# One core, a hybrid attention layer: the two maps of differential attention combined on VectorE

## Chip, cores and metric

One core of one Trainium2 chip runs the kernel. The metric is the device time of one execution in microseconds (us), lower is better. Short names of the engines: PE is TensorE, DVE VectorE, ACT ScalarE, POOL GpSimd, SP SyncE.

## The reference

One layer over 2048 rows of width 1024: a normalised projection, three groups of heads (stick-breaking attention, differential attention, attention into a memory), gates, and an output projection with a residual. The change touches the differential attention alone: 4 heads, each with two score maps of 32 dimensions, a causal mask by chunks of 64, and 64 values per row.

```python
sc = jnp.einsum('bqhmd,bkhmd->bhmqk', qb, k).astype(jnp.float32) * scale
allowed = key_chunk[None, :] <= q_chunk[:, None]
p = jax.nn.softmax(jnp.where(allowed, sc, -jnp.inf), axis=-1)
a = p[:, :, 0] - lam * p[:, :, 1]
return jnp.einsum('bhqk,bkhe->bqhe', a.astype(v.dtype), v)
...
return _rmsnorm(o, g_subln) * (1.0 - lambda_init)
```

All tensors are float32, and the result must be close to float32 arithmetic.

## The kernel before

Every engine runs a list of instructions written out by hand, in order; engines meet only by semaphores. The stages follow one another: projections, eight heads of stick-breaking attention, memory attention together with the projections of the differential heads, the differential stage (some 1386 to 1740 us of the profile), the output projection.

The differential stage has 32 slots. A head has 16 blocks of 128 query rows; a slot `s` takes a long one (block 15 - k) and a short one (block k), with k = s mod 8, so that each slot has 17 blocks of 128 keys. The names below are those of this document:

- S0 to S5, `df_scores`: scores in PSUM. S0 and S1 are map 0 of the long row block (the first 1024 keys, then (8 - k) x 128), S2 and S3 the same for map 1, S4 and S5 the short row block ((k + 1) x 128 keys) for both maps. Three pairs of PSUM banks are used in turn, so S(j + 3) waits for the exponential X(j).
- M0 to M5, `df_min` on VectorE: minimum of the negated scores of each row; after M1 and after M3 a small operation combines the two halves of the long row block.
- X0 to X5, `df_exp` on ScalarE: the exponential, with its row sum. X0 and X1 wait for the combined minimum after M1, X2 and X3 for that after M3, X4 and X5 for M4 and M5. Map 0 goes to `p1`, map 1 to `p2`.
- `df_stats` on VectorE: row sums, reciprocals, and the factor `-lambda * sum0 / sum1` of each row block. It waits for all six exponentials of its slot, and stands one slot later in the list.
- The difference `p1 + factor * p2`, in three parts (the first 1024 columns, the rest of the long row block, the short one), one slot later too: `df_weigh` (W0 to W2) scales `p2` on ScalarE, `df_difference` adds on GpSimd.
- T0 to T4, `df_turn` on TensorE, two slots later: 4, 4, 3, 3 and 3 blocks of `p1` are transposed into PSUM bank 6. E0 to E4, `df_evac`, move them to one of three parts of `at` in SBUF. There is one bank 6, so T(g) waits (`wait_evac`) for E(g - 1).
- V0 to V4, `df_values` on TensorE: products with the values. V(g) waits for E(g).
- For each pair of slots: `df_take` (ScalarE, moves the outputs), B, `df_turn_back` (TensorE, into bank 6), `df_rows` (VectorE, divides by the sum of map 0), `df_square`, `df_variance`, `df_root`, `df_norm`: the normalisation of the head's rows.

TensorE's list for a slot is S0 S1 T0 V4 S2 T1 V0 S3 T2 S4 V1 T3 V2 S5 T4 V3 (B), where the V4 is that of the slot before; the change leaves it as it is.

Of the kernel before, what the change touches and what calls it, by code (L numbers as in the profile page):

```python
# [47 lines left out]
HD = 64  # L48
# [64 lines left out]
def df_blocks(s, g):  # L113
# [6 lines left out]
EVAC_ACT = (0, 2, 4)  # L120


def evacs(G, on_act):

    return sum((g % N_GR in EVAC_ACT) == on_act for g in range(G))


OUT_ROWS = [row for k in range(SB // 2) for row in (SB - 1 - k, k)]
# [1 line left out]
def build(nc, x, mem, positions, w_wide, w_narrow, w_out, g_pre, g_post, g_mem, g_subln,  # L130
          df_lambda, const_sq, const_col, df_blocks_qk, out):
    ctx = ExitStack()
    with ctx:
# [3 lines left out]
        def sem(name):  # L137
            return ctx.enter_context(nc.semaphore(name))
# [22 lines left out]
        with ExitStack() as a:  # L161

            p2 = sb("p2", [P, 2, PAIR], F32, a)
# [101 lines left out]
            return psf[:, (j % 3) * KEYS:(j % 3 + 1) * KEYS]  # L265

        def df_stat(s, k, n=1):
            return small[:, 128 + 20 * (s % 3) + k:128 + 20 * (s % 3) + k + n]

        def df_rc(b):  # L270
            return small[:, 192 + 4 * (b % 3):196 + 4 * (b % 3)]

        def df_tmp(k, n):
            return small[:, 208 + k:208 + k + n]
# [7 lines left out]
        def col(k, u, n=1):  # L282
# [30 lines left out]
        df_p2s, df_a, df_t, df_at_a, df_at_d, df_o = (  # L313
            sem("df_" + n) for n in ("p2s", "a", "t", "at_a", "at_d", "o"))
# [268 lines left out]
        def _(pe):  # L583
# [249 lines left out]
                mm.then_inc(df_z, 1)  # L833

            def wait_evac(G):
                if G % N_GR in EVAC_ACT:
                    pe.wait_ge(df_at_a, evacs(G + 1, True))
                else:
                    pe.wait_ge(df_at_d, evacs(G + 1, False))
# [96 lines left out]
        def _(act):  # L936
# [247 lines left out]
                bias, total = df_stat(s, (4 if j < 4 else 6) + m), df_stat(s, (8, 9, 10, 11, 14, 15)[j])  # L1184
                nc.scalar.activation(dst, df_ps(j)[:, 0:keys], ACT.Exp, bias=bias, scale=-1.0, accum_out=total).then_inc(df_e, 1)  # L1185

            def df_weigh(s, part):
                if not 0 <= s < N_SL:
                    return
                h, big, small = df_pair(s)  # L1190
                first, end = ((0, KEYS), (KEYS, (big + 1) * P), ((big + 1) * P, PAIR))[part]
                act.wait_ge(df_kap, 2 * s + 1 + part // 2)
                x = p2[:, s % 2, first:end]
                nc.scalar.activation(x, x, ACT.Copy, scale=df_stat(s, (18, 18, 19)[part])).then_inc(df_p2s, 1)  # L1194

            def df_evac(s, g):
                if not 0 <= s < N_SL:
                    return
                G = s * N_GR + g
                w = GROUPS[g] * P  # L1200
                act.wait_ge(df_t, G + 1)
                if G >= 3:
                    act.wait_ge(df_o, G - 2)
                nc.scalar.activation(at[:, G % 3, 0:w], ps[:, 6, 0:w], ACT.Copy).then_inc(df_at_a, 1)

            def df_take(s):
                if s % 2 or not 0 <= s < N_SL:
# [7 lines left out]
            def df_square(s):  # L1215
                if s % 2 or not 0 <= s < N_SL:
                    return
                b = s // 2
                act.wait_ge(df_ob, b + 1)
                if b:  # L1220
                    act.wait_ge(df_ss, b)
                nc.scalar.activation(osq[:], osb[:, b % 2], ACT.Square).then_inc(df_sq, 1)
# [24 lines left out]
            for s in range(N_SL + 6):  # L1247
                df_evac(s - 2, 0)
                df_take(s - 4)
                df_exp(s, 0)  # L1250
                df_exp(s, 1)
                df_square(s - 5)
                df_weigh(s - 1, 0)
                df_evac(s - 2, 2)
                df_exp(s, 2)
                df_root(s - 5)
                df_exp(s, 3)
                df_exp(s, 4)
# [26 lines left out]
        def _(dve):  # L1285
# [282 lines left out]
            def df_stats(s):  # L1568
                if not 0 <= s < N_SL:
                    return  # L1570
                dve.wait_ge(df_e, (s + 1) * UNITS)
                n = 3 * s
                nc.vector.tensor_reduce(df_stat(s, 12, 2), df_stat(s, 8, 4).rearrange("p (m a) -> p m a", m=2), AXX, ALU.add).then_inc(df_st, 1)
                d = df_stat(s, 12, 4).rearrange("p (r m) -> p r m", r=2)
                if s % 2 == 0 and s >= 6:
                    dve.wait_ge(df_ob, s // 2 - 2)
                dve.wait_ge(df_st, n + 1)
                nc.vector.reciprocal(df_stat(s, 16, 2), d[:, :, 1]).then_inc(df_st, 1)
                nc.vector.reciprocal(df_rc(s // 2)[:, 2 * (s % 2):2 * (s % 2) + 2], d[:, :, 0]).then_inc(df_st, 1)
                dve.wait_ge(df_st, n + 2)  # L1580
                for r in range(2):
                    nc.vector.tensor_scalar(df_stat(s, 18 + r), df_stat(s, 16 + r), d[:, r, 0:1], minus_lam, ALU.mult, ALU.mult
                                            ).then_inc(df_kap, 1)

            def df_evac(s, g):
                if not 0 <= s < N_SL:
                    return
                G = s * N_GR + g
                w = GROUPS[g] * P
                dve.wait_ge(df_t, G + 1)  # L1590
                if G >= 3:
                    dve.wait_ge(df_o, G - 2)
                nc.vector.tensor_copy(at[:, G % 3, 0:w], ps[:, 6, 0:w]).then_inc(df_at_d, 1)
# [12 lines left out]
            def df_variance(s):
                if s % 2 or not 0 <= s < N_SL:
# [62 lines left out]
        def _(pool):  # L1670
# [35 lines left out]
            def df_difference(s):
                h, big, small_row = df_pair(s)
                for k, (first, end) in enumerate(((0, KEYS), (KEYS, (big + 1) * P), ((big + 1) * P, PAIR))):
                    a, x = p1[:, s % 3, first:end], p2[:, s % 2, first:end]
                    pool.wait_ge(df_p2s, 3 * s + k + 1)  # L1710
                    pool.sem_inc(pool_go, 1)
# [104 lines left out]
```

## Time and profile before

| | us |
|---|---|
| time, median of 3 runs (1940.18 to 1940.75) | 1940.71 |
| span of the profiled execution | 1935.0 |
| TensorE matmul busy | 1816.6 (94%) |
| VectorE busy | 1261.6 (65%) |
| ScalarE busy | 1072.6 (55%) |
| GpSimd busy | 607.1 (31%) |

The profile describes one execution; its span is from the first to the last instruction, and the 5.7 us by which the time of the runs is longer lie around it. The shares are means over stages that differ much. A timeline row gives the start in the span, the length, the engine, the line and the operation; a number in brackets is the time that the engine was idle ahead of it, with what it then waited for. Operations of one engine overlap a little, so from one start to the next is often less than the length of the first.

### The profile page before, as it was taken

Reading aid. Unit: us, or ns where it says so; the run is one execution under the profiler, and the core shown is the slowest. Engines: PE = TensorE matmul, PEld = TensorE weight load, DVE = VectorE, ACT = ScalarE, POOL = GpSimd, SP = SyncE. Lnnn points to the kernel's source line nnn. Section 1 sums busy time; section 2 is a strip of 40 time slices with the busy share of each in tenths; the row PEclk is TensorE's granted clock in tenths of the full one; section 3 lists DMA queues with packets and bytes.
Section 4 is the critical chain, followed back from the end, with each engine's and each line's share of the span. In section 5 each row is a group of like instructions: output and inputs, shape, how many; then the busy total and the mean of one; then the engine's idle time right before and its main releaser. Section 6 shows DMA issues by size and latency. Waiting matters only on the chain.

```text
span 1935.0 us, 34001 instructions
## 1 busy us (share of the span) xinstructions
PE 1816.6 (94%) x11424; PEld 1536.8 (79%) x11424; DVE 1261.6 (65%) x2639; ACT 1072.6 (55%) x2378; POOL 607.1 (31%) x563
## 2 busy tenths in 40 slices
PE   6999999899999999999999999999689999999998
PEld 5999999778787877777778787777467777778886
DVE  7704888577777777777777773534277777764553
ACT  6421112366666666766676753434289999972221
POOL 0000000044444444444444440101046767660000
PEclk9999999999999999999999989999689999999999
DMA  6423213200101010101010112413820404026532
GB/s 225 110 71 109 70 65 115 60 7 6 27 5 27 5 27 5 27 5 27 5 27 5 28 30 70 145 58 119 186 65 17 104 17 107 7 96 221 185 134 87
DMA packets 121905, 131.12 MB, mean 68 GB/s; under 512 B 82001, under 2 KB 94929, under 8 KB 120401
## 3 DMA queue, kind: packets, MB, share of 16 engines
q1 hardware_dynamic: 121184, 126.22, 22.6%
q0 software_dynamic: 624, 3.67, 0.8%
q8 instruction: 54, 0.88, 0.2%
q14 instruction: 43, 0.34, 0.1%
HBM read 87.92 MB, written 41.94 MB: 67 GB/s over the span
## 4 chain that ended last, share of the span: by engine, by line
PE 74%; DVE 9%; ACT 8%; issue 5%; POOL 3%; DMA 2%; SPq 0%; DVEq 0%; ACTq 0%; POOLq 0%
PE ps L699 9%; PE ps L685 6%; PE ps L653 6%; PE ps L654 5%; PE ps L655 5%; PE ps L636 4%; PE ps L638 4%; PE ps L637 4%; PE ps L901 3%; PE ps L903 3%; PE ps L902 3%; PE ps L673 3%; ACT p L1185 3%; PE ps L674 3%; PE ps L870 3%
## 5 line engine op out<-in xcount | busy, mean ns | idle before, releaser
L1682 POOL TENSOR_TENSOR ring_r<-ring,sp_hi 128x512 fp32r<-128x512 f32 (+1 forms) x320 | 359.9, 1125 | 434.2 <-DVE sp_hi L1444 434.2
L699 PEld LDWEIGHTS ps<-v,ring 128*128 128x128 f32 x2176 | 289.1, 195 | 62.5 <-issue 27.4
L699 PE MATMUL ps<-v,ring 128*128 128x65 f32 x2176 | 291.6, 274 | 20.1 <-ACT ring L1084 12.4
L1072 ACT ACTIVATE ring<-ps 128x512 f32<-128x512 f32 (+1 forms) x320 | 170.3, 532 | 216.3 <-PE ps L674 128.6
L1441 DVE SCALAR_TENSOR_TENSOR ring<-ring,ps 128x512 f32<-128x512 f32 (+1 forms) x320 | 191.7, 599 | 44.5 <-ACT ring L1077 41.8
L636 PE MATMUL ps<-w_hl,ht_hi 128*128 128x256 f32 x768 | 213.5, 278 | 0.7 <-DVE w_hl L1288 0.6
L637 PE MATMUL ps<-w_hl,ht_hi 128*128 128x256 f32 x768 | 213.2, 278 | 0.0
L638 PE MATMUL ps<-w_hl,ht_lo 128*128 128x256 f32 x768 | 213.2, 278 | 0.0
L1562 DVE TENSOR_REDUCE small<-ps 128x1 f32<-128x1024 f32 (+4 forms) x192 | 168.9, 906 | 61.0 <-PE ps L831 49.2
L653 PE MATMUL ps<-ht_hi,w_hl 128*128 128x512 f32 x448 | 199.4, 445 | 5.2 <-DVE sb_s L1471 4.3
L1712 POOL TENSOR_TENSOR p<-p 128x1024 f32<-128x1024 f32 (+4 forms) x96 | 165.2, 1733 | 117.1 <-ACT p L1194 117.1
L1084 ACT ACTIVATE ring<-ps 128x512 f32<-128x512 f32 (+1 forms) x320 | 170.2, 532 | 29.0 <-PE ps L685 27.5
L1185 ACT ACTIVATE p<-ps,small 128x1024 f32<-128x1024 f32 (+4 forms) x192 | 164.3, 862 | 36.1 <-DVE small L1566 35.7
L1077 ACT ACTIVATE ring<-ring 128x512 f32<-128x512 f32 (+1 forms) x320 | 180.9, 565 | 1.0
L654 PE MATMUL ps<-ht_lo,w_hl 128*128 128x512 f32 x448 | 179.5, 401 | 0.0
L655 PE MATMUL ps<-ht_hi,w_hl 128*128 128x512 f32 x448 | 179.0, 400 | 0.0
L1458 DVE SCALAR_TENSOR_TENSOR acc<-ps,acc 128x256 f32<-128x256 f32 (+3 forms) x288 | 108.2, 376 | 87.6 <-PE ps L699 82.5
L870 PE MATMUL ps<-at,v 128*64 128x128 f32 x1088 | 152.9, 280 | 0.0
L637 PEld LDWEIGHTS ps<-w_hl,ht_hi 128*128 128x128 f32 x768 | 145.2, 189 | 0.0
L636 PEld LDWEIGHTS ps<-w_hl,ht_hi 128*128 128x128 f32 x768 | 144.2, 188 | 1.2 <-DVE ring L1421 0.9
L685 PE MATMUL ps<-sp_hi,negtri 128*128 128x512 f32 (+1 forms) x320 | 130.7, 408 | 14.6 <-POOL ring_r L1682 14.5
L638 PEld LDWEIGHTS ps<-w_hl,ht_lo 128*128 128x128 f32 x768 | 144.2, 188 | 0.0
(200 smaller groups left out, 3800.1 us busy)
## 6 DMA issues: line engine op xcount, KB each, us to landing
xb<-in_x SPq DMA_DIRECT2D x16, 512.0 KB, 3.9
gate_scr<-ring SPq DMA_DIRECT2D x64, 128.0 KB, 1.8
cs<-rot_scr SPq DMA_DIRECT2D x32, 256.0 KB, 3.8
gb<-gate_scr SPq DMA_DIRECT2D x16, 512.0 KB, 3.8
yb<-y_scr SPq DMA_DIRECT2D x16, 512.0 KB, 4.6
xr<-in_x SPq DMA_DIRECT2D x16, 512.0 KB, 4.3
out_y<-ob SPq DMA_DIRECT2D x16, 512.0 KB, 2.9
w_raw<-in_w_narrow SPq DMA_DIRECT2D x15, 512.0 KB, 3.8
```

What stands on the lines that cost most here:

```text
L636: pe.matmul(dst, ht_hi[:, dc, s:s + P], w_hi(WIDE, dc), start=(dc == 0), stop=False)
L637: pe.matmul(dst, ht_hi[:, dc, s:s + P], w_lo(WIDE, dc), start=False, stop=False)
L638: mm = pe.matmul(dst, ht_lo[:, dc, s:s + P], w_hi(WIDE, dc), start=False, stop=(dc == DC - 1))
L653: pe.matmul(ps[:, bank, :], w_hi(NARROW, dc), ht_hi[:, dc, cols], start=(dc == 0), stop=False)
L654: pe.matmul(ps[:, bank, :], w_hi(NARROW, dc), ht_lo[:, dc, cols], start=False, stop=False)
L655: mm = pe.matmul(ps[:, bank, :], w_lo(NARROW, dc), ht_hi[:, dc, cols], start=False, stop=(dc == DC - 1))
L685: mm = pe.matmul(ps[:, Z_BANK[i % 5], j0 * P:TQ], negtri[:], part[:, i % 4, j0 * P:TQ], start=False, stop=True, skip_group_check=True)
L699: mm = pe.matmul(ps[:, 4 + i % 2, j * (HD + 1):(j + 1) * (HD + 1)], ring[:, 4 + i % 2, j * P:(j + 1) * P], v1[:, kb, :], start=True, stop= ...
L870: mm = pe.matmul(ps[0:HD, 7, o0:o0 + P], v, at[:, G % 3, n * P:(n + 1) * P], start=(kb == 0), stop=(kb == row))
L1185: nc.scalar.activation(dst, df_ps(j)[:, 0:keys], ACT.Exp, bias=bias, scale=-1.0, accum_out=total).then_inc(df_e, 1)
L1441: nc.vector.scalar_tensor_tensor(out=sp_, in0=sp_, scalar=Z_MAX, in1=ps[:, Z_BANK[i % 5], j0 * P:], op0=ALU.min, op1=ALU.max).then_inc(sb_ ...
L1682: nc.gpsimd.tensor_tensor(ring_r[:, i % 4, j0 * P:], ring[:, i % 4, j0 * P:], sp_hi[:, i % 4, j0 * P:].bitcast(F32), ALU.subtract).then_in ...
```

## The change

The difference becomes one VectorE operation for each part, `df_combine` (C0 to C2: `p1 = p2 * factor + p1`). W0 to W2 on ScalarE and the three additions on GpSimd are gone. All five moves E0 to E4 are on ScalarE (E1 and E3 were on VectorE). The square of the head's rows goes from ScalarE to GpSimd. In `df_stats` one reciprocal takes four columns and one operation makes both factors.

```diff
@@ ScalarE
-            def df_weigh(s, part):
...
-                act.wait_ge(df_kap, 2 * s + 1 + part // 2)
-                x = p2[:, s % 2, first:end]
-                nc.scalar.activation(x, x, ACT.Copy, scale=df_stat(s, (18, 18, 19)[part])).then_inc(df_p2s, 1)
...
                 df_exp(s, 1)
-                df_square(s - 5)
-                df_weigh(s - 1, 0)
+                df_evac(s - 2, 1)
+                df_exp(s, 2)
                 df_evac(s - 2, 2)
-                df_exp(s, 2)
                 df_root(s - 5)
                 df_exp(s, 3)
+                df_evac(s - 2, 3)
                 df_exp(s, 4)
                 df_evac(s - 2, 4)
-                df_weigh(s - 1, 1)
-                df_weigh(s - 1, 2)
                 df_exp(s, 5)
@@ VectorE
-                nc.vector.reciprocal(df_stat(s, 16, 2), d[:, :, 1]).then_inc(df_st, 1)
-                nc.vector.reciprocal(df_rc(s // 2)[:, 2 * (s % 2):2 * (s % 2) + 2], d[:, :, 0]).then_inc(df_st, 1)
...
+                nc.vector.reciprocal(df_inverse(s), df_stat(s, 12, 4)).then_inc(df_st, 1)
...
+            def df_combine(s, part):
...
+                a, x = p1[:, s % 3, first:end], p2[:, s % 2, first:end]
+                dve.wait_ge(df_kap, s + 1)
+                nc.vector.scalar_tensor_tensor(out=a, in0=x, scalar=df_stat(s, 16 + part // 2), in1=a,
+                                               op0=ALU.mult, op1=ALU.add).then_inc(df_a, 1)
...
                 df_stats(s - 1)
-                df_evac(s - 2, 1)
                 df_min(s, 2)
+                df_combine(s - 1, 0)
                 df_min(s, 3)
                 df_variance(s - 5)
                 df_min(s, 4)
-                df_evac(s - 2, 3)
+                df_combine(s - 1, 1)
                 df_min(s, 5)
+                df_combine(s - 1, 2)
                 df_rows(s - 4)
@@ GpSimd
-                    nc.gpsimd.tensor_tensor(a, a, x, ALU.add).then_inc(df_a, 1)
...
+                nc.gpsimd.tensor_tensor(osq[:], osb[:, b % 2], osb[:, b % 2], ALU.mult).then_inc(df_sq, 1)
```

ScalarE's list in one slot with k = 1, from E0 on, before. Line 1204 is a move E, 1185 an exponential, 1222 the square, 1194 the weighing, 1231 and 1233 the root:

```order
L1204 ACTIVATE at<-ps 128x512 [waits df_o,df_t]
L1185 ACTIVATE p1,small<-ps,small 128x1024 [waits df_mn,df_t]
L1185 ACTIVATE p1,small<-ps,small 128x896 [waits df_mn]
L1222 ACTIVATE osq<-osb 128x256 [waits df_ss,df_ob]
L1194 ACTIVATE p2<-p2,small 128x1024 [waits df_kap]
L1204 ACTIVATE at<-ps 128x384 [waits df_o,df_t]
L1185 ACTIVATE p2,small<-ps,small 128x1024 [waits df_mn,df_a]
L1231 ACTIVATE small<-small 128x4 [waits df_nr,df_ss]
L1233 ACTIVATE small<-small 128x4 [waits df_ln]
L1185 ACTIVATE p2,small<-ps,small 128x896 [waits df_mn,df_a]
```

The same stretch of ScalarE's list in the changed kernel (1183 is a move, 1173 an exponential, 1201 and 1203 the root):

```order
L1183 ACTIVATE at<-ps 128x512 [waits df_o,df_t]
L1173 ACTIVATE p1,small<-ps,small 128x1024 [waits df_mn,df_t]
L1173 ACTIVATE p1,small<-ps,small 128x896 [waits df_mn]
L1183 ACTIVATE at<-ps 128x512 [waits df_o,df_t]
L1173 ACTIVATE p2,small<-ps,small 128x1024 [waits df_mn,df_a]
L1183 ACTIVATE at<-ps 128x384 [waits df_o,df_t]
L1201 ACTIVATE small<-small 128x4 [waits df_nr,df_ss]
L1203 ACTIVATE small<-small 128x4 [waits df_ln]
L1173 ACTIVATE p2,small<-ps,small 128x896 [waits df_mn,df_a]
L1183 ACTIVATE at<-ps 128x384 [waits df_o,df_t]
```

The weighing is gone, E1 stands where it stood, and E2 has moved from ahead of X2 to behind it.

VectorE's list in the same slot, from M0 on, before. Line 1562 is a minimum M, 1566 the combined minimum, 1573 to 1582 the statistics, 1593 a move E:

```order
L1562 TENSOR_REDUCE small<-ps 128x1 [waits df_z,df_a]
L1562 TENSOR_REDUCE small<-ps 128x1 [waits df_z]
L1566 TENSOR_REDUCE small<-small 128x1 [waits df_b]
L1573 TENSOR_REDUCE small<-small 128x2 [waits df_e]
L1578 RECIPROCAL small<-small 128x2 [waits df_st]
L1579 RECIPROCAL small<-small 128x2
L1582 TENSOR_SCALAR small<-small 128x1 [waits df_st]
L1582 TENSOR_SCALAR small<-small 128x1
L1593 COPY at<-ps 128x512 [waits df_o,df_t]
L1562 TENSOR_REDUCE small<-ps 128x1 [waits df_z] x2
L1566 TENSOR_REDUCE small<-small 128x1 [waits df_b]
```

And in the changed kernel (1530 is a minimum, 1534 the combined one, 1540 to 1547 the statistics, 1557 a combining):

```order
L1530 TENSOR_REDUCE small<-ps 128x1 [waits df_z,df_a]
L1530 TENSOR_REDUCE small<-ps 128x1 [waits df_z]
L1534 TENSOR_REDUCE small<-small 128x1 [waits df_b]
L1540 TENSOR_REDUCE small<-small 128x2 [waits df_e]
L1544 RECIPROCAL small<-small 128x4 [waits df_st,df_ob]
L1547 SCALAR_TENSOR_TENSOR small<-small 128x2 [waits df_st]
L1530 TENSOR_REDUCE small<-ps 128x1 [waits df_z]
L1557 SCALAR_TENSOR_TENSOR p1<-p2,small,p1 128x1024 [waits df_kap]
L1530 TENSOR_REDUCE small<-ps 128x1 [waits df_z]
L1534 TENSOR_REDUCE small<-small 128x1 [waits df_b]
```

The move E1 ahead of M2 is gone, and C0 with its 1024 columns has come between M2 and M3, which stood side by side.

## Rows read from the trace of the kernel before

**Rows 1.** Stretches: limits, length, busy PE, PEld, DVE, ACT, POOL, clock, DMA, GB/s

```profile
1500.00:1600.00 100.00, 94.07 (x616) 70.29 (x614) 75.13 (x159) 94.34 (x198) 69.29 (x69) 1.00 0.27 60
1600.00:1700.00 100.00, 95.62 (x627) 71.50 (x626) 76.59 (x160) 96.14 (x203) 71.37 (x69) 1.00 0.25 55
```

**Rows 2.** Groups by line, 1380 to 1740 us: count, busy us, mean ns, idle before

```profile
L1194 ACT ACTIVATE p<-p,small 128x1024 f32<-128x1024 f32 (+4 forms) x96 | 83.0, 902 | 0.0
L1204 ACT ACTIVATE at<-ps 128x384 f32<-128x384 f32 (+1 forms) x96 | 50.5, 526 | 10.7 <-PE ps L854 10.0
L1593 DVE COPY at<-ps 128x512 f32<-128x512 f32 x64 | 39.7, 621 | 18.2 <-PE ps L854 17.8
```

**Rows 3.** Waits, 1420 to 1740 us: us in total, times, longest

```profile
POOL p L1712 <- ACT p L1194: 90.5, 53, 4.1
...
PE ps L854 <- ACT at L1204: 7.2, 12, 1.4
```

**Rows 4.** Timeline of TensorE: T0 of the first slot and of slot 30

```profile
1418.38 1.05 PE L854 MATMUL ps<-ident,p 128*128 128x128 f32 x4
...
1720.17 0.66 PE L854 MATMUL ps<-ident,p 128*128 128x128 f32 x4
```

**Rows 5.** Timeline of TensorE in two slots: T3, S5, S0, T1, T3, S0

```profile
1607.43 0.55 PE L854 MATMUL ps<-ident,p 128*128 128x128 f32 x3
...
1608.71 0.56 PE L831 MATMUL ps<-df_k,df_q 128*128 128x512 f32 x2
...
1610.72 0.91 PE L831 MATMUL ps<-df_k,df_q 128*128 128x512 f32 x3
...
1613.87 0.63 PE L854 MATMUL ps<-ident,p 128*128 128x128 f32 x4 [0.34 <-POOL p L1712]
...
1617.52 0.55 PE L854 MATMUL ps<-ident,p 128*128 128x128 f32 x3
...
1620.47 0.85 PE L831 MATMUL ps<-df_k,df_q 128*128 128x512 f32 x3
```

**Rows 6.** Timeline of all engines: E4, B, S0, M0 and M1, minimum, X0, X1

```profile
1506.49 0.49 ACT L1204 ACTIVATE at<-ps 128x384 f32<-128x384 f32 x1
...
1507.13 0.43 PE L880 MATMUL ps<-ident,ots 64*128 64x64 f32 x4 [0.24 <-ACT at L1204]
1507.49 1.02 PE L831 MATMUL ps<-df_k,df_q 128*128 128x512 f32 x4
...
1508.32 1.96 DVE L1562 TENSOR_REDUCE small<-ps 128x1 f32<-128x1024 f32 x2 [0.30 <-PE ps L831]
...
1510.31 0.16 DVE L1566 TENSOR_REDUCE small<-small 128x1 f32<-128x2 f32 x1
1510.38 0.15 DVE L1573 TENSOR_REDUCE small<-small 128x2 f32<-128x4 f32 x1
1510.56 1.11 ACT L1185 ACTIVATE p<-ps,small 128x1024 f32<-128x1024 f32 x1 [0.97 <-DVE small L1566]
...
1510.83 0.46 DVE L1582 TENSOR_SCALAR small<-small 128x1 f32<-128x1 f32 x2
...
1511.67 0.79 ACT L1185 ACTIVATE p<-ps,small 128x640 f32<-128x640 f32 x1
```

**Rows 7.** VectorE, first stage: timeline, then a group by line (2048 columns)

```profile
20.22 1.28 DVE L1325 SCALAR_TENSOR_TENSOR hb<-xb,small,gpre_b 128x1024 f32<-128x1024 f32 x1
21.42 0.15 DVE L1320 TENSOR_SCALAR small<-small 128x1 f32<-128x1 f32 x1
...
L1368 DVE SCALAR_TENSOR_TENSOR red<-turns,red 128x2048 f32<-128x2048 f32 x2 | 4.6, 2291 | 0.1
```

**Rows 8.** Groups by shape, 1380 to 1740 us: the minimum over 640 columns

```profile
L1562 DVE TENSOR_REDUCE small<-ps 128x1 f32<-128x640 f32 x16 | 13.1, 817 | 2.9 <-PE ps L831 2.9
```

**Rows 9.** Stretches as in rows 1: start and end of the stage

```profile
1380.00:1390.00 10.00, 5.01 (x18) 3.99 (x18) 0.91 (x4) 0.17 (x1) 0.98 (x2) 0.50 1.11 260
...
1720.00:1730.00 10.00, 7.95 (x60) 5.94 (x58) 3.25 (x10) 6.72 (x12) 5.61 (x5) 1.00 0.59 210
```

More of the change, by code:

```diff
@@ L117, in df_blocks @@
     return every[GROUP_AT[g]:GROUP_AT[g] + GROUPS[g]]
-EVAC_ACT = (0, 2, 4)
-def evacs(G, on_act):
-    return sum((g % N_GR in EVAC_ACT) == on_act for g in range(G))
 OUT_ROWS = [row for k in range(SB // 2) for row in (SB - 1 - k, k)]
@@ L267, in df_stat, with df_inverse @@
         def df_stat(s, k, n=1):
-            return small[:, 128 + 20 * (s % 3) + k:128 + 20 * (s % 3) + k + n]
-        def df_rc(b):
-            return small[:, 192 + 4 * (b % 3):196 + 4 * (b % 3)]
+            return small[:, 128 + 18 * (s % 3) + k:128 + 18 * (s % 3) + k + n]
+        def df_inverse(s, n=1):
+            return small[:, 184 + 4 * (s % 6):184 + 4 * (s % 6) + 4 * n]
         def df_tmp(k, n):
@@ L312, in build @@
         df_z, df_mn, df_b, df_e, df_st, df_kap = (sem("df_" + n) for n in ("z", "mn", "b", "e", "st", "kap"))
-        df_p2s, df_a, df_t, df_at_a, df_at_d, df_o = (
-            sem("df_" + n) for n in ("p2s", "a", "t", "at_a", "at_d", "o"))
+        df_a, df_t, df_at, df_o = (sem("df_" + n) for n in ("a", "t", "at", "o"))
         df_oc, df_ot, df_ob, df_sq, df_ss, df_var, df_ln, df_y0, df_nr, df_r, df_g, df_yok = (
@@ L835, in wait_evac @@
             def wait_evac(G):
[L836 to L839, printed above, removed]
+                pe.wait_ge(df_at, G + 1)
             def df_turn(s, g):
@@ L1185, in df_exp @@
                 nc.scalar.activation(dst, df_ps(j)[:, 0:keys], ACT.Exp, bias=bias, scale=-1.0, accum_out=total).then_inc(df_e, 1)
-            def df_weigh(s, part):
[L1188 to L1191, printed above, removed]
-                act.wait_ge(df_kap, 2 * s + 1 + part // 2)
-                x = p2[:, s % 2, first:end]
-                nc.scalar.activation(x, x, ACT.Copy, scale=df_stat(s, (18, 18, 19)[part])).then_inc(df_p2s, 1)
             def df_evac(s, g):
@@ L1203, in df_evac @@
                     act.wait_ge(df_o, G - 2)
-                nc.scalar.activation(at[:, G % 3, 0:w], ps[:, 6, 0:w], ACT.Copy).then_inc(df_at_a, 1)
+                nc.scalar.activation(at[:, G % 3, 0:w], ps[:, 6, 0:w], ACT.Copy).then_inc(df_at, 1)
             def df_take(s):
@@ L1213, in df_take @@
                 nc.scalar.activation(ots[:], ps[0:HD, 7, :], ACT.Copy).then_inc(df_oc, 1)
[L1215 to L1222, printed above, removed]
             def df_root(s):
@@ L1571, in df_stats @@
                 dve.wait_ge(df_e, (s + 1) * UNITS)
-                n = 3 * s
                 nc.vector.tensor_reduce(df_stat(s, 12, 2), df_stat(s, 8, 4).rearrange("p (m a) -> p m a", m=2), AXX, ALU.add).then_inc(df_st, 1)
-                d = df_stat(s, 12, 4).rearrange("p (r m) -> p r m", r=2)
                 if s % 2 == 0 and s >= 6:
                     dve.wait_ge(df_ob, s // 2 - 2)
-                dve.wait_ge(df_st, n + 1)
-                nc.vector.reciprocal(df_stat(s, 16, 2), d[:, :, 1]).then_inc(df_st, 1)
-                nc.vector.reciprocal(df_rc(s // 2)[:, 2 * (s % 2):2 * (s % 2) + 2], d[:, :, 0]).then_inc(df_st, 1)
[L1580 to L1585, printed above, removed]
+                dve.wait_ge(df_st, 2 * s + 1)
+                nc.vector.reciprocal(df_inverse(s), df_stat(s, 12, 4)).then_inc(df_st, 1)
+                dve.wait_ge(df_st, 2 * s + 2)
+                sums, inverse = (x.rearrange("p (r m) -> p r m", r=2) for x in (df_stat(s, 12, 4), df_inverse(s)))
+                nc.vector.scalar_tensor_tensor(out=df_stat(s, 16, 2), in0=sums[:, :, 0], scalar=minus_lam, in1=inverse[:, :, 1],
+                                               op0=ALU.mult, op1=ALU.mult).then_inc(df_kap, 1)
+            def df_combine(s, part):
                 if not 0 <= s < N_SL:
                     return
[L1588 to L1593, printed above, removed]
+                h, big, small_row = df_pair(s)
+                first, end = ((0, KEYS), (KEYS, (big + 1) * P), ((big + 1) * P, PAIR))[part]
+                a, x = p1[:, s % 3, first:end], p2[:, s % 2, first:end]
+                dve.wait_ge(df_kap, s + 1)
+                nc.vector.scalar_tensor_tensor(out=a, in0=x, scalar=df_stat(s, 16 + part // 2), in1=a,
+                                               op0=ALU.mult, op1=ALU.add).then_inc(df_a, 1)
             def df_rows(s):
@@ L1601, in df_rows @@
                     dve.wait_ge(df_r, b - 1)
-                dve.wait_ge(df_st, 3 * (2 * b + 2))
+                dve.wait_ge(df_st, 2 * (2 * b + 2))
                 nc.vector.tensor_tensor(osb[:, b % 2], ps[:, 6, 0:4 * HD].rearrange("p (j d) -> p j d", j=4),
-                                        df_rc(b).unsqueeze(2).broadcast_to((P, 4, HD)), ALU.mult).then_inc(df_ob, 1)
+                                        df_inverse(2 * b, 2).rearrange("p (j m) -> p j m", m=2)[:, :, 0:1].broadcast_to((P, 4, HD)), ALU.mult).then_inc(df_ob, 1)
             def df_variance(s):
@@ L1703, in _, with df_square @@
             load_blocks(1)
[L1706 to L1711, printed above, removed]
-                    nc.gpsimd.tensor_tensor(a, a, x, ALU.add).then_inc(df_a, 1)
+            def df_square(b):
+                pool.wait_ge(df_ob, b + 1)
+                if b:
+                    pool.wait_ge(df_ss, b)
+                pool.sem_inc(pool_go, 1)
+                nc.gpsimd.tensor_tensor(osq[:], osb[:, b % 2], osb[:, b % 2], ALU.mult).then_inc(df_sq, 1)
             def df_norm(b):
@@ L1743, in _ @@
             for s in range(N_SL + 6):
-                if s < N_SL:
-                    df_difference(s)
+                if s >= 4 and s % 2 == 0:
+                    df_square((s - 4) // 2) if s < N_SL + 4 else None
                 if s >= 5 and s % 2:
```

## Prediction

> **What bounds the kernel now.** I read the busy shares by stretch first, then the groups of the stage, the waits, and last the timeline of single slots. The change lies in the differential stage alone. There ScalarE is busy 94 to 96% of the time, TensorE 94 to 96%, VectorE 75 to 77%, GpSimd about 70% [rows 1]. Two engines are near full, but TensorE is not the one that sets the pace: of the groups on ScalarE, the weighing of the second map alone is 83.0 us in 96 operations [rows 2], and the longest wait of the stage is GpSimd's adding waiting for that weighing (90.5 us), while TensorE's turning waits for a ScalarE move only 7.2 us in 12 times [rows 3]. So ScalarE's list of work is the bound, with GpSimd's addition behind it.
>
> The length of a slot comes from the first and last T0 of the 30 slots that run everything: 1418.38 and 1720.17, so 301.79 / 30 = **10.06 us a slot** [rows 4]. TensorE's own work in a slot: from S0 at 1610.72 to the next at 1620.47 are 9.75 us, less one wait of 0.34 us for GpSimd, so 9.41; B, in every second slot, adds (1610.72 - 1607.43) - (1620.47 - 1617.52) = 0.34, half of it on average: about **9.6 us** [rows 5]. That is what a slot could fall to.
>
> **The change, part by part.** *ScalarE* loses W0 to W2, 83.0 / 32 = 2.6 us a slot, and the square; it gains E1 and E3, two moves of a mean 0.53 us [rows 2], 1.05. Net -1.6 us at least: its sum falls from 0.95 x 10.06 = 9.6 to about 8.0, under TensorE's 9.6. *VectorE* loses E1 and E3 (39.7 / 32 = 1.2 us) [rows 2] and gains C0 to C2 over 17 x 128 = 2176 columns. No row shows this operation with these operands; the nearest is the same operation with two float32 inputs and a pointer scalar in SBUF, 1024 columns in 1.28 us, whose successor starts 1.20 after it, and 2048 columns in 2.29 [rows 7]. So C0 costs 1.20 us, C1 and C2 about 1.0 us per 1024 columns plus 0.15. Bounds: 1.1 (the pure slope, 1024 columns in 2.29 - 1.28 = 1.01, and a start) to 1.3 (nothing overlapped). The sum is 2.2 + 3 x 0.15 = 2.7; VectorE's total goes from 0.76 x 10.06 = 7.6 to some 9. *GpSimd* loses all adds and gains one small square per two slots; its list becomes short, and nothing on it is late: the square is issued when the scaled rows are there and is wanted only in the middle of the next slot. The smaller statistics chain on VectorE saves one reciprocal and one of two small operations, 0.2 us.
>
> By these sums a slot would be TensorE's 9.6. But the order on ScalarE has changed as well, and that opens a ring. T3 may overwrite bank 6 only after E2 has moved T2's result out. Before, E2 stood ahead of X2 on ScalarE; now it stands behind X2. X2 waits for the minimum over M2 and M3. VectorE is in order, and C0 now lies between M2 and M3. M3 needs S3, and the list ahead of M3 on VectorE begins with M0, which needs S0; TensorE reaches S0 only after T3, V2, S5, T4, V3 of the slot before, since it is in order too. So there is a closed ring: T3 to S0 on TensorE, S0 to M0, then VectorE without a gap to the minimum after M3, X2, E2, T3. One turn of the ring is one slot, and no engine can shorten it by being idle elsewhere.
>
> Its length, piece by piece. T3 to S0: 1607.43 to 1610.72 is 3.29 with B, 1617.52 to 1620.47 is 2.95 without, both back to back; mean **3.12** [rows 5]. S0's start to M0's: 1507.49 to 1508.32, **0.83**. M0 and M1 until the combined minimum starts: 1508.32 to 1510.31, 1.99 for 1024 + 640 columns; over the eight slots of a head M1 has 576 on average, 64 less at about 1 ns each: **1.92**. From there to the place of the small products 1510.83, 0.52, and 0.2 (an estimate: half of that row's 0.46 for two) until M2 can start, less 0.03 for one reciprocal gone: **0.70**. M2: the pair of 1024 + 640 takes 1.96 at 1508.32, less 0.82 for 640 columns alone [rows 6, 8]: **1.14**. C0: **1.20**. M3 with 576 columns until the minimum starts, 0.82 less 0.07: **0.75**. Minimum's start to an exponential that waits for it: 1510.31 to 1510.56, **0.25**. X2 until the next ScalarE operation: 1510.56 to 1511.67, **1.11**. A move of 384 columns from its start until TensorE's start behind it: 1506.49 to 1507.13, **0.64** [rows 6, 8]. Sum 3.12 + 0.83 + 1.92 + 0.70 + 1.14 + 1.20 + 0.75 + 0.25 + 1.11 + 0.64 = **11.66 us**. In the slots with long small rows VectorE is late for M0 as well: S5 comes 1.28 after T3 (1607.43 to 1608.71) [rows 5], then 0.8 to the start of M5, 1.14 and 1.07 for M5 and C2 at 1024 and 896 columns, 4.3 us against 2.95 + 0.83 = 3.8: half a microsecond in one slot of eight, a third in another, **0.1** on average. The slot is **11.75 us**, and in it TensorE waits at T3 for E2 for most of 11.75 - 9.6 = 2.1 us (part of it at T2, for E1).
>
> What the rest of the slot needs fits into it: E0 and the taking of a pair lie before X0, whose end is due at S3, 1.1 us before C0 ends by the same rows. The two slots ahead of the 30 (no turning) and the two behind them (turning and moves in a row, no scores) are unchanged within 2 us: two of the five moves there go from 0.62 to 0.53 mean, the adds no longer delay them, and the combining is as long as the wait that it replaces.
>
> Sum: 30 x (11.75 - 10.06) = 50.7 us. The profiled span is 1935.0 us, so 1985.7; the runs have a median of 1940.71, so 5.7 lie around the span, and the forecast is **1991 us**.
>
> **A rule against the change.** The rows with two float32 inputs from SBUF show 2048 columns in 2.29 us, one column in 1.04 ns beyond the start [rows 7]. The Trainium skill, "Vector Engine (DVE) Microarchitecture Reference", section "Points that are easy to get wrong", says that a scalar_tensor_tensor with two SBUF sources that are not bf16 halves throughput. By that rule the combining would cost twice as much and the sum would be some 2023 in place of 1991; the trace does not agree with it on these two lines, 1.04 ns a column, and the measurement decides. What half the rate would do here is worked out from rows in rival C.
>
> **The rivals.** *A, faster: TensorE becomes the bound.* If the ring does not close (E2 ready before V1 is done), a slot is 9.6, 30 x (9.6 - 10.06) = -14 us, 1926. For it: ScalarE's and VectorE's sums, 8.0 and 9, are under 9.6, and the waits on ScalarE and GpSimd go. Against it: it needs X2 to start 2.1 us earlier than the pieces give, and each piece is a measured distance between instructions in a fixed order. It turns into a loss once the ring exceeds 10.06 us, 1.7 below my sum. *B, no change:* the ring is about 10.06, because VectorE's pieces overlap more than in the rows; it needs all of C0 and half a microsecond more to vanish. 1937 to 1945. *C, the combining at half the rate:* twice the column time, so C0 costs 1.07 more, in the ring: 30 x 1.07 = 32 us more, 2023. Against it: the rows above. *D, TensorE's clock falls:* with waits of 2 us a slot the granted clock could fall to 1.2 GHz, as in the stretch with TensorE half idle, 0.50; but with 7.95 of 10 us busy at the end of the stage it stayed at 1.00 [rows 9], and the forecast leaves 9.6 / 11.75 = 82% busy. If a third of the slots ran at the lower level, their 9.6 us of TensorE work would double, some 7 us more in each of ten: 2060. That the change doesn't do what it says is not open: the operations are gone from one list and stand in the other.
>
> **How the numbers follow.** Forecast 0.83, A 0.05, B 0.04, C 0.04, D 0.04. For the forecast's range: five handovers in the ring at 0.07 less each, no late M0 and C0 at 1.1 give 11.66 - 0.35 - 0.10 = 11.2, that is +34, 1975; C0 at 1.3, handovers 0.07 longer and 0.1 more for late moves give 12.3, +67, 2008. With some room for waits that I left out, 1970 to 2010; that leaves A, B, C and D outside, 0.17 together. Faster by over 0.2% (about what a measurement here can tell from no change): A, 0.05. Within: B, 0.04. Slower: the rest, 0.91.
>
> **What would show it.** In the profile after: slots of about 11.7 us between T0s; TensorE's turning waiting for ScalarE's moves some 40 to 60 us in the stage, where it was 7; ScalarE idle before X2, for the minimum, a microsecond and more a slot; VectorE with no gap from M0 to M3; C0 near 1.28 us; GpSimd nearly idle; granted clock 1.00. The prediction is wrong if T3 does not wait, if slots are under 11 us, or if a combining takes over 1.5 us.

## Result and the profile after

The changed kernel takes **1998.49 us** (median of 4 runs, 1995.69 to 2000.59) against 1940.6 (1940.18 to 1940.75) for the kernel before, run beside it: a ratio of **1.0302, 95% interval 1.0288 to 1.0317**, slower. The profiled execution of the kernel after has a span of 1998.8 us; that of before had 1935.0.

The page of the kernel after, its parts 1 (busy us, share of the span, instructions) and 4 (the chain that ended last, by engine):

```profile
span 1998.8 us, 33746 instructions
...
PE 1831.1 (92%) x11424; PEld 1547.3 (77%) x11424; DVE 1308.1 (65%) x2607; ACT 1034.7 (52%) x2330; POOL 453.6 (23%) x483
...
PE 71%; DVE 17%; issue 5%; ACT 4%; DMA 2%; SPq 1%; POOL 1%; DVEq 0%; ACTq 0%; POOLq 0%
```

ScalarE and GpSimd have less to do than before (1034.7 us against 1072.6, 453.6 against 607.1), and the time is longer. The chain that ended last has moved to VectorE: its share was 9% and is 17%, while ScalarE's went from 8% to 4%. The stretches of 100 us, columns as in rows 1:

```profile
1500.00:1600.00 100.00, 84.26 (x496) 63.09 (x493) 71.03 (x118) 66.95 (x149) 19.11 (x35) 0.90 0.27 59
1600.00:1700.00 100.00, 81.73 (x518) 60.52 (x518) 76.74 (x126) 70.71 (x156) 19.10 (x35) 0.98 0.24 53
```

In [rows 1] TensorE and ScalarE were busy 94 to 96%; now no engine is over 85%. A stage in which every engine has idle time and which yet runs slower is one in which the engines wait for each other in turn. The last-but-two number is new as well: the granted clock, 1.00 before, is 0.90 and 0.98.

The waits of 1420 to 1800 us (us in total, times, longest), to be held against [rows 3]:

```profile
DVE small L1530 <- PE ps L822: 80.9, 55, 4.2
...
ACT p L1173 <- DVE small L1534: 61.1, 54, 2.6
PE ps L842 <- ACT at L1183: 55.8, 55, 2.2
ACT at L1183 <- PE ps L842: 49.4, 61, 3.1
```

These are the links of the predicted ring: VectorE's minima wait for TensorE's scores, ScalarE's exponentials for the minima, TensorE's turning for ScalarE's moves (7.2 us before; now 55.8, some 39 of it at T3 and 18 at T2), and the moves for the turning. The groups of the two operations that the change adds, 1380 to 1810 us (busy us, mean ns | idle before):

```profile
L1557 DVE SCALAR_TENSOR_TENSOR p<-p,small 128x1024 f32<-128x1024 f32 (+4 forms) x96 | 95.3, 995 | 0.0
...
L1183 ACT ACTIVATE at<-ps 128x384 f32<-128x384 f32 (+1 forms) x160 | 85.0, 531 | 51.7 <-PE ps L842 51.1
```

The combining keeps VectorE busy 95.3 / 32 = 3.0 us a slot, overlaps with its neighbours included, and a move still takes 0.53 us. T0 of the first slot and of slot 30, TensorE's timeline, to be held against [rows 4]:

```profile
1422.76 1.05 PE L842 MATMUL ps<-ident,p 128*128 128x128 f32 x4
...
1784.89 0.66 PE L842 MATMUL ps<-ident,p 128*128 128x128 f32 x4
```

So 362.13 / 30 = **12.07 us a slot**, where it was 10.06: 60.3 us of the 63.8 by which the spans differ. The rest is 4.4 us that this execution was later at its first T0 already (its first S0 was at 1390.25 against 1386.37), less 0.9 behind the last.

**The ring, read from one slot.** The timeline of all engines from one M0 to the next, in a slot with k = 1 (M1 and M3 have 896 columns there):

```profile
1608.74 2.22 DVE L1530 TENSOR_REDUCE small<-ps 128x1 f32<-128x1024 f32 x2 [0.30 <-PE ps L822]
...
1611.00 0.15 DVE L1534 TENSOR_REDUCE small<-small 128x1 f32<-128x2 f32 x1
...
1611.53 0.22 DVE L1547 SCALAR_TENSOR_TENSOR small<-small 128x2 f32<-128x2 f32 x1
1611.67 1.22 DVE L1530 TENSOR_REDUCE small<-ps 128x1 f32<-128x1024 f32 x1
...
1612.81 1.27 DVE L1557 SCALAR_TENSOR_TENSOR p<-p,small 128x1024 f32<-128x1024 f32 x1
1614.00 1.08 DVE L1530 TENSOR_REDUCE small<-ps 128x1 f32<-128x896 f32 x1
...
1615.12 0.15 DVE L1534 TENSOR_REDUCE small<-small 128x1 f32<-128x2 f32 x1
...
1615.37 1.11 ACT L1173 ACTIVATE p<-ps,small 128x1024 f32<-128x1024 f32 x1 [1.44 <-DVE small L1534]
...
1616.47 0.48 ACT L1183 ACTIVATE at<-ps 128x384 f32<-128x384 f32 x1
...
1617.10 0.52 PE L842 MATMUL ps<-ident,p 128*128 128x128 f32 x3 [1.37 <-ACT at L1183]
...
1620.13 1.08 PE L822 MATMUL ps<-df_k,df_q 128*128 128x512 f32 x4
...
1620.97 2.09 DVE L1530 TENSOR_REDUCE small<-ps 128x1 f32<-128x1024 f32 x2 [1.21 <-PE ps L822]
```

VectorE has no bracket from M0 to the second minimum: it does not wait once, and everything else waits for it. Then X2, E2, T3, S0 and the next M0 follow, each behind the one before. From start to start, beside the prediction's pieces (0.32 added to M1 and to M3 for 896 columns in place of the mean 576, and 2.95 in place of the mean 3.12 from T3 to S0, as this slot has no B):

| piece | forecast, us | measured, us |
|---|---|---|
| M0 and M1, to the minimum | 1.92 + 0.32 | 2.26 |
| statistics, to M2 | 0.70 | 0.67 |
| M2 | 1.14 | 1.14 |
| C0 | 1.20 | 1.19 |
| M3, to the minimum | 0.75 + 0.32 | 1.12 |
| minimum to X2 | 0.25 | 0.25 |
| X2 to E2 | 1.11 | 1.10 |
| E2 to T3 | 0.64 | 0.63 |
| T3 to S0 | 2.95 | 3.03 |
| S0 to M0 | 0.83 | 0.84 |
| sum | 12.13 | 12.23 |

**Where the slots are longer than that.** Of the 30 slots most lie between 10.8 and 12.9 us and follow k. Six are 13.1 to 16.0 us; in five of them the granted clock fell, and after two of these falls it was still low at the start of the next slot. Two stretches of 3 us in such a place (columns as in rows 1), then TensorE's timeline there:

```profile
1474.00:1477.00 3.00, 0.96 (x9) 0.66 (x7) 2.29 (x5) 2.04 (x5) 0.00 (x0) 1.00 0.23 93
1477.00:1480.00 3.00, 3.00 (x15) 2.23 (x14) 0.95 (x1) 1.80 (x4) 0.00 (x0) 0.63 0.02 5
```

```profile
1472.65 0.52 PE L842 MATMUL ps<-ident,p 128*128 128x128 f32 x3 [0.65 <-ACT at L1183]
...
1476.63 0.52 PE L842 MATMUL ps<-ident,p 128*128 128x128 f32 x3 [2.04 <-ACT at L1183]
1477.08 0.88 PE L858 MATMUL ps<-at,v 128*64 128x128 f32 x6
...
1479.58 1.54 PE L858 MATMUL ps<-at,v 128*64 128x128 f32 x6
```

TensorE waits 0.65 us at T2 and 2.04 us at T3, and is busy 0.96 of 3 us. Behind that the granted clock is 0.63 of 2.4 GHz, a mean over 3 us of its two levels, 1.2 and 2.4 GHz, and six products with the values that took 0.88 us take 1.54. From T0 to T0 and against the mean of the slots of the same k that kept the full clock, these five are longer by 2.3, 2.8, 1.8, 2.5 and 2.2 us, some 11.5 us together; without that a slot is (362.1 - 11.5) / 30 = **11.69 us**. Part of the difference may be the longer wait ahead of the fall, and not the clock; the run with filler products below tells them apart.

### The profile page after: what moved, and what is told of

It reads as the page before. It is cut to its first block, busy times and chain, and to the rows that moved or that the text cites. A ratio compares the mean times of both kernels' runs of the same rounds, so it can differ in the third digit from the quotient of the medians.

```text
span 1998.8 us, 33746 instructions
## 1 busy us (share of the span) xinstructions
PE 1831.1 (92%) x11424; PEld 1547.3 (77%) x11424; DVE 1308.1 (65%) x2607; ACT 1034.7 (52%) x2330; POOL 453.6 (23%) x483
## 4 chain that ended last, share of the span: by engine, by line
PE 71%; DVE 17%; issue 5%; ACT 4%; DMA 2%; SPq 1%; POOL 1%; DVEq 0%; ACTq 0%; POOLq 0%
PE ps L690 9%; PE ps L676 6%; PE ps L644 6%; DVE small L1530 6%; PE ps L645 5%; PE ps L646 5%; PE ps L629 3%; PE ps L627 3%; PE ps L628 3%; PE ps L858 3%; PE ps L664 3%; PE ps L889 3%; PE ps L891 3%; PE ps L890 3%; PE ps L665 3%
## 5 line engine op out<-in xcount | busy, mean ns | idle before, releaser
L858 PE MATMUL ps<-at,v 128*64 128x128 f32 x1088 | 159.1, 288 | 0.0
L842 PE MATMUL ps<-ident,p 128*128 128x128 f32 x544 | 91.7, 286 | 59.1 <-ACT at L1183 55.8
```

Source lines behind the costliest of these rows:

```text
L858: mm = pe.matmul(ps[0:HD, 7, o0:o0 + P], v, at[:, G % 3, n * P:(n + 1) * P], start=(kb == 0), stop=(kb == row))
```

## Experiments

The theory is the ring of the prediction, closed by C0 between M2 and M3 and by E2 behind X2. The first rival is that the totals of the engines or the combining itself set the slot. Chips differ a little, so each kernel has its ratio to the kernel before on the same chip (medians 1938.24, 1933.69 and 1935.91 us for the three groups of runs).

**Open the ring on ScalarE.** E2 goes ahead of X2 again; nothing else changes.

```diff
                 df_evac(s - 2, 1)
-                df_exp(s, 2)
                 df_evac(s - 2, 2)
+                df_exp(s, 2)
```

> The changed kernel with one move put back: on ScalarE E2 stands ahead of X2 again (E0, take, X0, X1, E1, E2, X2, root, X3, E3, X4, E4, X5). Theory of the ring: T3 no longer waits for X2, but T4 still waits for E3, which stands behind X3, so a ring stays: T4 to S0 1.42, S0 to M0 0.83, VectorE to the minimum after M3 5.71, 0.25, X2 1.11, root 0.2, X3 0.74, E3 to T4 0.64, about 10.9 us a slot against 11.7 (changed kernel, slots at full clock). 30 x 0.8 = 24 us less: about 1974, T3 waiting hardly at all, T4 some 0.5 to 1 us a slot. Rival (a single engine for all five moves is what is slow, the order does not matter): 1998, no change.

Measured: 1960.65 us (1958.25 to 1966.7), ratio 1.0122 (1.0101 to 1.0142). The 30 slots take 329.94 us, 11.0 each. The same work on the same engines, in another order, gives back 1.8 of the 3.0%. The slot is about as long as expected (10.9): 0.7 us shorter than the 11.69 above, 21 us in 30. The time fell by more than expected, as about 11 us more come from the clock, which is 0.99 in the stretch of 1430 to 1730 us where it was 0.95. T3 no longer waits; the waits that are left are at T2 and T4:

```profile
1607.91 0.52 PE L842 MATMUL ps<-ident,p 128*128 128x128 f32 x3 [0.80 <-ACT at L1183]
...
1609.61 0.55 PE L842 MATMUL ps<-ident,p 128*128 128x128 f32 x3
...
1612.07 0.52 PE L842 MATMUL ps<-ident,p 128*128 128x128 f32 x3 [0.69 <-ACT at L1183]
```

Those are T2, T3 and T4 of one slot, TensorE's timeline. T4 waits for E3 behind X3, the ring that was expected to stay. T2 waits for E1, which the change put behind X1 and so behind the minimum of M0 and M1: one more chain, through M0, X0, X1, E1, T2 and the next S0, that lay under the first. It is some 10.5 us long, the slot of the run with both orders below, where T2 still waits and T3 and T4 do not. The time did not stay at the rival's 1998.

**Open the ring on VectorE.** C0 goes behind M3.

```diff
                 df_min(s, 2)
-                df_combine(s - 1, 0)
                 df_min(s, 3)
+                df_combine(s - 1, 0)
```

> The changed kernel with C0 behind M3 and its combined minimum on VectorE (M2, M3, minimum, C0, variance, M4, C1, M5, C2); ScalarE's list as in the changed kernel. Theory of the ring: it loses C0's 1.2 us and keeps all else, 10.5 us a slot, 30 x 1.2 = 36 us less than the changed kernel: about 1962. Rival (the combining costs by its mere work on VectorE): the same work, 1998, no change.

Measured: 1963.61 us (1957.54 to 1965.75), ratio 1.0120 (1.0100 to 1.0139), 328.20 us for the 30 slots, 10.94 each. The time is the expected one, but not the slot, which was to be 10.5: against the changed kernel in the same slots, full clock in both, it is shorter by 0.6 to 1.2 us, mostly by some 0.8, and seldom by all of C0's 1.2; the clock gave the rest, with three falls in place of five. M3, from VectorE's timeline in a slot with k = 3:

```profile
1614.40 0.82 DVE L1530 TENSOR_REDUCE small<-ps 128x1 f32<-128x640 f32 x1 [0.21 <-PE ps L822]
```

Without C0 ahead of it M3 waits for S3. It starts 1.43 us behind M2 (at 1612.97) in place of the 1.14 of two minima side by side, so that 1.19 - 0.29 = 0.90 us are won; this slot is 10.53 us where it was 11.42. TensorE's waits of 1420 to 1800 us have this line, which was 55.8:

```profile
PE ps L842 <- ACT at L1183: 30.0, 51, 1.0
```

Either link, taken out alone, gives 1.8 of the 3.0%. That the two agree so closely is in part chance, as what is left differs: the chains over E3 and E1 there, the wait for S3 and more falls of the clock here.

**One operation, inside the ring and outside it.** A minimum over 1024 columns whose result nobody reads is added on VectorE in 30 of the 32 slots, once between C0 and M3, once between C1 and M5.

```diff
+            def df_extra(s):
...
+                wide = ident[:].unsqueeze(1).broadcast_to((P, 8, P))
+                nc.vector.tensor_reduce(small[:, 240 + 8 * (s % 2):248 + 8 * (s % 2)], wide, AXX, ALU.min).then_inc(df_xtra, 1)
...
                 df_combine(s - 1, 0)
+                df_extra(s)
                 df_min(s, 3)
```

> The changed kernel with one operation more on VectorE in slots 2 to 31, a reduce over 1024 columns from SBUF (about 1.15 us) whose result nobody reads, between C0 and M3. Theory of the ring: it lies in the ring, 30 x 1.15 = +35 us against the changed kernel: about 2033. Rival (VectorE's load): the same +35, here and in the run with it outside.

Measured: 2065.04 us (2058.56 to 2073.49), ratio 1.0668 (1.0644 to 1.0691). Slots at the full clock are longer by 1.12 to 1.20 us (13.37 against 12.17, 12.11 against 10.99 for the same k), which is the whole operation (1.21 us long, and overlapping a little with the next), as the ring has it. The other 32 us above the expected 2033 go with the clock: the wait at T3 is now 2.0 to 3.2 us, and the granted clock is below 1.00 in 24 of the 30 slots. The six others, with waits of 2.2 to 2.6 us at T3, kept it. The 30 slots take 426.23 us. TensorE's timeline at one of them, then its stretches:

```profile
1435.88 0.52 PE L843 MATMUL ps<-ident,p 128*128 128x128 f32 x3 [0.79 <-ACT at L1184]
...
1439.91 0.52 PE L843 MATMUL ps<-ident,p 128*128 128x128 f32 x3 [2.26 <-ACT at L1184]
1440.36 1.41 PE L859 MATMUL ps<-at,v 128*64 128x128 f32 x6
```

```profile
1437.00:1440.00 3.00, 0.74 (x7) 0.52 (x6) 2.57 (x5) 1.82 (x4) 0.00 (x0) 1.00 0.00 0
1440.00:1443.00 3.00, 3.00 (x13) 2.05 (x13) 0.47 (x1) 1.62 (x5) 0.00 (x0) 0.59 0.00 0
```

The other place:

```diff
                 df_combine(s - 1, 1)
+                df_extra(s)
                 df_min(s, 5)
```

> The same operation more, in the same slots, but between C1 and M5, where VectorE waits 1.5 to 3 us for S5. Theory of the ring: hidden, 1998 within 5 us. Rival (VectorE's load): +35 us, 2033, as with it inside.

Measured: 1997.01 us (1995.73 to 1999.07), ratio 1.0305 (1.0287 to 1.0322), where the changed kernel has 1.0302. The operation is there, and costs nothing. Stretches of the kernel after, then of this one, columns as in rows 1:

```profile
1430.00:1780.00 350.00, 291.77 (x1819) 217.38 (x1820) 262.27 (x433) 243.32 (x541) 58.46 (x113) 0.96 0.19 48
```

```profile
1430.00:1780.00 350.00, 291.42 (x1836) 216.90 (x1834) 297.33 (x465) 245.54 (x547) 59.56 (x119) 0.97 0.19 48
```

VectorE works 35 us more in 350 and the time is the same; the same operation a few places earlier costs 68 (2065.04 - 1997.01). Slot for slot, 20 of the 30 agree with the changed kernel within 0.1 us, and the other ten lie at or next to a fall of the clock in one of the two traces. That rules out the engines' totals as the bound.

**What the falls of the clock cost.** Three small products whose result nobody reads are put on TensorE ahead of T3, where it waits anyway.

```diff
+            def df_fill(s):
...
+                for n in range(3):
+                    pe.matmul(ps[HD:P, 7, 0:P], ident[:, 0:HD], ident[:], start=True, stop=True)
...
                 df_values((s - 2) * N_GR + 2 - 1)
+                df_fill(s - 2)
                 df_turn(s - 2, 3)
```

> The changed kernel with three small products of the identity matrix more on TensorE in each slot, in the time in which it waits for E2 ahead of T3 (some 0.8 us of work; the results go to a part of PSUM that nobody reads). In the changed kernel six slots of 30 were 1.6 to 2.8 us longer than their like, 11 us in all, each with the granted clock below 1.00 in its stretch. Theory: the waits in the ring bring the clock down; with the filler it stays at 1.00 and the time falls by some 11 us, to 1987. Rival: the falls of the clock come from elsewhere (or the filler is too little), and the time stays at 1998; if the filler reached into the ring, a few us more.

Measured: 1984.68 us (1978.14 to 1987.05), ratio 1.0252 (1.0212 to 1.0292): half a per cent less than the changed kernel, by more work. Its stretch, the column of the clock 1.00 where it was 0.96:

```profile
1430.00:1780.00 350.00, 298.14 (x2061) 223.93 (x2059) 269.45 (x442) 248.38 (x549) 61.19 (x121) 1.00 0.20 48
```

The slots that ran at the full clock in the kernel after are unchanged (11.42, 11.53, 10.99, 12.17 us). The long ones got shorter: the five and the slot behind the fourth, each against the same slot in this run, by 1.1, 3.1, 1.8, 1.8, 0.9 and 1.5 us, and the 30 slots take 351.72 us, 10.4 less. So the clock cost some 10 us, and part of the 11.5 read above was the longer wait. One slot still fell (13.62 us, clock 0.87), behind waits of 0.72 us ahead of a score and 0.94 at T2, where there is no filler. The two intervals of the ratios still touch, so the size rests on the traces more than on the times.

**Both links and more.** C0 behind M3, E2 ahead of X2, E3 right behind X2:

```diff
-                df_exp(s, 2)
                 df_evac(s - 2, 2)
+                df_exp(s, 2)
+                df_evac(s - 2, 3)
...
-                df_evac(s - 2, 3)
...
-                df_combine(s - 1, 0)
                 df_min(s, 3)
+                df_combine(s - 1, 0)
```

> The changed kernel with both orders mended: E2 ahead of X2 and E3 directly behind X2 on ScalarE (X0, X1, E1, E2, X2, E3, root, X3, X4, E4, X5), and C0 behind M3 and its minimum on VectorE. Theory of the ring: the longest ring left runs from T4 over S0, M0 to M3 without C0, X2 and E3 to T4, 1.42 + 0.83 + 4.51 + 0.25 + 1.11 + 0.64 = 8.8 us, under TensorE's own 9.6; so TensorE is the bound but for small waits at T2 (E1 stands behind X1), 9.6 to 10.0 us a slot: 1925 to 1940, about as the kernel before or a little faster. Rival (moves on a single engine are slow in any order): no faster than the better of the two single edits, 1960.

Measured: 1950.04 us (1943.2 to 1952.84), ratio 1.0077 (1.0047 to 1.0108), 315.82 us for the 30 slots, 10.53 each: less than hoped, since T2 still waits 0.45 to 0.94 us for E1 in most slots, and the clock fell in two. So E1 moves too, on top of this:

```diff
                 df_exp(s, 0)
-                df_exp(s, 1)
                 df_evac(s - 2, 1)
+                df_exp(s, 1)
```

> As the run with both orders, and E1 one place further ahead, between X0 and X1, so that T2 no longer waits for it. Theory of the ring: the 0.3 to 0.9 us a slot that T2 waits for E1 go, some 30 x 0.4 = 12 us less than with both orders, 1920 to 1930, if TensorE's own 9.6 us is the floor. Rival: X1, which now starts 0.5 us later, holds S4 back by as much, and nothing is won.

Measured: 1937.62 us (1934.33 to 1942.78), ratio 1.0020 (1.0004 to 1.0036), 305.90 us, 10.2 a slot; T2's wait is gone. The stretch of 1430 to 1730 us in the kernel after, then in this one:

```profile
1430.00:1730.00 300.00, 249.06 (x1541) 185.62 (x1542) 222.23 (x363) 207.68 (x462) 50.33 (x97) 0.95 0.18 41
```

```profile
1430.00:1730.00 300.00, 288.01 (x1854) 212.16 (x1853) 266.69 (x434) 244.57 (x548) 67.41 (x120) 1.00 0.23 56
```

This kernel has every operation of the changed one on the same engine, in another order on two lists, and 1.0302 has become 1.0020. So neither the combining on VectorE nor the five moves on ScalarE nor the square on GpSimd costs the 3%; the order does. The 30 slots took 9.9 us less than in the run before, where 12 were expected. The time is not the 1920 to 1930 expected, and S4 now waits 0.4 us for X1, which is later. With V1 ahead of S4 on TensorE, on top of this:

```diff
-                df_scores(s, 4)
                 df_values((s - 2) * N_GR + 2 - 1)
+                df_scores(s, 4)
```

> As the run with the moves early, and on TensorE V1 ahead of S4 (S3, T2, V1, S4, T3). There S4 waited 0.3 to 0.4 us a slot for X1, which E1 now delays, with V1 ready behind it. Theory: V1's 1.04 us cover that wait, 30 x 0.35 = 10 us less than with the moves early, 0.995 to 0.998 of the kernel before. Rival: S4 and with it M4 and X4 come a microsecond later and hold back S1 of the next slot or T4, and nothing is won (1.002).

Measured: 1935.49 us (1924.98 to 1940.6, 12 runs), ratio 0.9994 (0.9979 to 1.0009), 10.05 a slot: the kernel before, to within what can be told, and not the 0.995 to 0.998 expected, as a slot became 0.15 us shorter and not 0.35. And with the statistics behind M3 as well:

```diff
-                df_stats(s - 1)
                 df_min(s, 2)
                 df_min(s, 3)
+                df_stats(s - 1)
```

> As the run with V1 ahead of S4, and on VectorE the statistics behind M3 and its minimum, so that M2 and M3 follow M0 and M1 directly. Theory: the minimum after M3 comes up to 0.7 us earlier, which shortens the rest of the ring over X2 and E3 where VectorE and not S3 is late, above all in the slot with 1024 columns in M1 and M3 that takes 11.5 to 11.8 us with the moves early: some 0.5 us in one to three slots of eight, 2 to 6 us in all. Rival: M3 waits for S3 anyway, no difference.

Measured: 1939.77 us (1935.56 to 1943.21), ratio 1.0020 (1.0007 to 1.0033), 10.21 a slot. No gain where 2 to 6 us less were expected; the waits it brought were not followed up.

**E1 and E3 back on VectorE.** With E2 ahead of X2; C0 stays where the change put it. The semaphore that counts the two moves is left out below.

```diff
-                df_evac(s - 2, 1)
-                df_exp(s, 2)
                 df_evac(s - 2, 2)
+                df_exp(s, 2)
...
-                df_evac(s - 2, 3)
...
                 df_stats(s - 1)
+                df_evac(s - 2, 1)
                 df_min(s, 2)
...
                 df_min(s, 4)
+                df_evac(s - 2, 3)
                 df_combine(s - 1, 1)
```

> The changed kernel with E1 and E3 back on VectorE at their old places (E1 behind the statistics, E3 behind M4), and E2 ahead of X2 and E4 behind X4 on ScalarE as in the kernel before; C0 stays between M2 and M3. Only the combining and the square are then moved. Theory of the ring: T4 waits for E3, which stands behind M4 on VectorE: T4 to S0 1.42, 0.83, M0 to the statistics 2.62, E1 0.6, M2 1.14, C0 1.20, M3 0.83, M4 0.65, E3 0.65, 9.9 us a slot, and VectorE's own list is 9 + 1.1 = 10.1: 10.1 to 10.5 us, 1940 to 1955. Rival (C0's place alone makes the loss): 1998.

Measured: 1961.32 us (1957.92 to 1964.14), ratio 1.0136 (1.0101 to 1.0171), 10.96 a slot, worse than expected. VectorE is busy 276 of 300 us (1430 to 1730) and ScalarE waits for its minima, by the waits of 1420 to 1730 us:

```profile
ACT p L1185 <- DVE small L1544: 63.4, 48, 2.5
PE ps L831 <- ACT p L1185: 27.0, 31, 1.8
```

Here VectorE's list itself is nearly full. The kernel with E2 ahead of X2 alone had 1.0122 (1.0101 to 1.0142), so the moves E1 and E3 gain nothing by going back to VectorE, and which engine is better for them cannot be told from these two. On ScalarE other places for them brought 1.0020.

## Why the prediction held, and where it missed

1. *What bounds the kernel before.* The two reliefs the prediction drew from it came: ScalarE fell to 67 to 71% busy, GpSimd to 19%. Neither bought anything, as the ring had it. That ScalarE's list was what bounded the kernel before is not shown: with that list relieved and the ring's waits gone, the best order tried still needs 10.05 us a slot, as the kernel before did.
2. *The ring.* Shown. Its pieces agree within 0.1 us each in the slot read above. Opening either of its two new links gives 1.8% back, other places for the same operations give 2.8% back, and one more minimum costs its whole length inside the ring and nothing outside it. Rivals A and B, which need the ring open or 1.7 us shorter, fall.
3. *Its length.* 11.75 us forecast; 11.69 without the slots that fell, 11.72 in the run with filler products.
4. *C0.* 1.20 us from start to start forecast, 1.19 measured. Rival C, the half rate, needed 1.07 more; at 1.27 us for 1024 columns it falls. The Trainium skill ("Vector Engine (DVE) Microarchitecture Reference", "Points that are easy to get wrong") says that two sources in SBUF that are not bf16 halve the throughput of this operation. The trace does not agree, with 1024 columns in 1.27 us here and in 1.28 in [rows 7], and 2048 in 2.29 there.
5. *The waits.* TensorE's turning on ScalarE's moves 40 to 60 us forecast, 55.8 measured.
6. *The step that failed: "granted clock 1.00".* The prediction weighed rival D as a case of its own, with a third of the slots slow, and kept the clock out of its likeliest sum, because it had stayed at 1.00 in a stretch 7.95 of 10 us busy [rows 9]. Here TensorE was busy 249 of 300 us, a larger share, and the clock was 0.95; ahead of the fall shown above TensorE was busy 0.96 of 3 us, with one wait of 2.04. The clock fell in five of 30 slots, not ten, and cost about 10 us by the kernel with filler products. That is more than the 7.2 us by which the forecast of +50.7 lies under the +57.9 of the medians.
7. *A misread base.* The 5.7 us between the profiled span of before and the median were taken to lie around the span. In every run measured here that distance is 1.7 to 1.9 us; the profiled execution of before was then, as an estimate, one of about 1936.8 us, 4 us under its median. The forecast, a median plus a difference, was not moved by it, but spans of two single executions compare no closer than that: they differ by 63.8 us, the medians by 57.9, and besides those 4 us the profiled execution of after lay 2.1 us over its median.

Open: why the first slot of the profiled execution begins 4 us later, ahead of all that the change touches, was not tried; nor why the clock falls in some slots and not in others: slot 12 waits 1.71 us at T3 both in the kernel after and with the minimum outside the ring, and fell only in the first, while slot 15 waits 2.2 us in both and fell only in the second; nor what keeps the best of the orders tried at 10.05 us a slot, where TensorE's own work is 9.6.

## What to carry to other kernels

When work moves between engines with lists in order, sum the totals, but then follow each wait back through the lists until it either ends or comes round to itself: a closed ring set the time here, whatever the shares. Where an operation stands then matters more than its length; the same minimum cost 68 us in one place and nothing a few places later. Undoing one link shows the ring at once, but expect another, a little shorter, under it.

## What was not expected of the hardware

TensorE's granted clock fell to its lower level inside a stage in which TensorE was busy over 80% on the mean, behind waits of 1.4 to 2.0 us at T3 with little work around them: 0.63 over 3 us in the kernel after, with the same six products at 1.54 in place of 0.88 us, and 0.59 with the minimum inside the ring, behind 2.26 us. The length of one wait did not decide it: with C0 behind M3 the clock fell behind waits of 0.85 us ahead of a score and 0.94 at T2, and it stayed at 1.00 behind 2.18 us in slot 15 of the kernel after. Three small products in the wait at T3 brought the stage from 0.96 to 1.00. Waits in a stage like this one can so cost more than their length: a minimum that puts 1.15 us more of them into each of 30 slots is 34.5 us by its length, and brought 68.
